# A second PSUM bank for the sums of prompt attention, and a later store of the prompt's result

## The edit

Prompt attention no longer takes its bank from the ring `ot`. Its units are numbered in order of time (0 to 31); the odd ones from unit 7 on use bank 7, all others bank 6. Unit 0 waits until the norm `s.0` has read its sums out of bank 6, unit 7 until the norm `s.a` has read its own out of bank 7. Units 1 to 6 wait for the multiplication of the unit before, those from unit 8 on for that of two units before. Apart from this, SyncE waits for the first product of unit 19 of the last up stage before it stores the prompt's result.

```diff
+        UNITS_P = [("p", seq, hp) for vb in range(4) for seq in range(4) for hp in (2 * vb, 2 * vb + 1)]
+
+        def bank_p(x):
+
+            i = UNITS_P.index(x)
+            return banks[7] if i >= 7 and i % 2 else banks[6]
...
                 def weigh(x):
                     _, seq, hp = x
-                    b = open_in(ot, x)
+                    b = bank_p(x)
+                    i = UNITS_P.index(x)
+                    if i == 0:
+                        pe.wait_ge(*LNV.of(("s.0", "post", 1)))
+                    elif i == 7:
+                        pe.wait_ge(*LNV.of(("s.a", "pre", 1)))
+                    else:
+                        pe.wait_ge(*OO.of(UNITS_P[i - 1 if i < 7 else i - 2]))
...
-                    act.activation(out=t, in_=ot.tile(x)[:, 256:512], func=AF.Ln).then_inc(*LNR.up(x))
+                    act.activation(out=t, in_=bank_p(x)[:, 256:512], func=AF.Ln).then_inc(*LNR.up(x))
...
-                    dve.tensor_tensor(out=qT_p[:, hp, seq * 256:(seq + 1) * 256], in0=ot.tile(x)[:, 0:256], in1=rec_p.tile(x),
+                    dve.tensor_tensor(out=qT_p[:, hp, seq * 256:(seq + 1) * 256], in0=bank_p(x)[:, 0:256], in1=rec_p.tile(x),
                                       op=ALU.mult).then_inc(*OO.up(x))
-                    ot.ended(x, OO, x)
                     rec_p.ended(x, OO, x)
...
+
+            sp.wait_ge(*MM.of(("u", "s.1", 19, 0)))
             for c in range(8):
                 for blk in range(2):
                     sp.wait_ge(*XUP.of(("p.1", blk, c)))
```

## The computation

```python
# prompt attention of the second layer, 32 sequences of 256 tokens, 16 heads of 64
sc = jnp.einsum('bqhd,bkhd->bhqk', qi, k).astype(jnp.float32) * scale
p = jax.nn.softmax(sc, axis=-1)
return jnp.einsum('bhqk,bkhd->bqhd', p.astype(v.dtype), v)
...
def _swiglu(h, w_gate, w_up, w_down):
    return (jax.nn.silu(h @ w_gate) * (h @ w_up)) @ w_down
...
    xp = xp + gt_fp * _rmsnorm(_swiglu(fp, ffn_w_gate[i], ffn_w_up[i], ffn_w_down[i]), g[3])
    xs = xs + gt_fs * _rmsnorm(_swiglu(fs, ffn_w_gate[i], ffn_w_up[i], ffn_w_down[i]), g[3])
```

## The kernel as it stood

| | before |
|---|---|
| median of 3 runs | 1400.18 us |
| the profiled execution, its own time | 1398.63 us |
| its span on the slowest core (core 2) | 1397.1 us |
| spans of the eight cores | 1386.0 to 1397.1 us |
| PE busy | 1259.0 us (90%) |
| ACT busy | 585.0 us (42%) |
| DVE busy | 505.1 us (36%) |
| PE in the chain that ended last | 74% |
| DMA in the chain that ended last | 9% |
| stores of the prompt's result, 8 of 512 KB, issue to landing (median) | 24.8 us |
| down loads into the extra buffers (`wdx`), 4 of 704 KB, issue to landing (median) | 36.6 us |
| other down loads (`wd`), 28 of 704 KB, issue to landing (median) | 7.4 us |

### Its profile

The page is one execution under the profiler, slowest core; times in us unless marked ns, Lnnn a source line. Parts: engine busy times, 40 slices in busy tenths (PEclk is TensorE's granted clock), DMA queues, the critical chain, the costliest instruction groups (busy, mean ns, idle before and its releaser), DMA issues.

```text
span 1397.1 us, 21998 instructions; the slowest of 8 cores (1386.0 to 1397.1 us)
## 1 busy us (share of the span) xinstructions
PE 1259.0 (90%) x7450; PEld 615.4 (44%) x7450; DVE 505.1 (36%) x904; ACT 585.0 (42%) x1078; POOL 129.3 (9%) x249
## 2 busy tenths in 40 slices
PE   1289899999999989999879999989899999999895
PEld 0144345444444445555434544644334444444342
DVE  0378771732200183210454330924244433017103
ACT  1577466631112363112467645744344214342121
POOL 1000100011100001101000000111111010101000
PEclk9999879999999999999999999999999999999997
DMA  9956953458865647855735543565365344939961
GB/s 176 242 138 153 151 141 61 75 98 146 150 109 93 102 77 125 142 86 93 138 77 116 132 86 58 101 99 87 65 118 91 57 76 78 164 62 175 212 109 60
DMA packets 48970, 157.85 MB, mean 113 GB/s; under 512 B 5953, under 2 KB 12129, under 8 KB 48610
## 3 DMA queue, kind: packets, MB, share of 16 engines
q0 software_dynamic: 34752, 124.17, 52.6%
q1 hardware_dynamic: 14114, 32.28, 6.9%
HBM read 265.91 MB, written 14.68 MB: 201 GB/s over the span
## 4 chain that ended last, share of the span: by engine, by line
PE 74%; DMA 9%; issue 6%; DVE 5%; ACT 5%; SPq 1%; DVEq 0%; POOL 0%; ACTq 0%; POOLq 0%
PE ps L445 32%; PE ps L484 17%; PE ps L509 5%; PE ps L622 5%; DMA w<-guW 4%; DMA Xp<-xT_p 3%; DVE tn L1307 2%; PE ps L639 2%; PE ps L403 1%; PE ps L567 1%; PE ps L532 1%; PE ps L392 1%; PE ps L413 1%; PE ps L672 1%; PE ps L593 1%
## 5 line engine op out<-in xcount | busy, mean ns | idle before, releaser
L445 PE MATMUL ps<-hT_p,w 128*128 128x512 bf16 x1408 | 323.4, 383 | 8.1 <-DMA w<-guW 7.6
L445 PEld LDWEIGHTS ps<-hT_p,w 128*128 128x128 bf16 x1408 | 132.6, 98 | 172.7 <-issue 26.1
L445 PE MATMUL ps<-hT_s,w 128*128 128x512 bf16 (+1 forms) x880 | 168.7, 348 | 11.9 <-DMA w<-guW 9.0
L961 ACT ACTIVATE sq<-ps 128x512 bf16<-128x512 f32 x112 | 64.0, 571 | 250.3 <-PE ps L484 202.2
L484 PE MATMUL ps<-act_p,wd 128*128 128x512 bf16 x704 | 157.2, 379 | 0.0
L982 ACT ACTIVATE sg<-ps 128x512 f32<-128x512 f32 (+1 forms) x110 | 61.3, 559 | 224.6 <-PE ps L445 224.4
L445 PEld LDWEIGHTS ps<-hT_s,w 128*128 128x128 bf16 x880 | 86.6, 99 | 88.7 <-issue 20.6
L484 PEld LDWEIGHTS ps<-act_p,wd 128*128 128x128 bf16 x704 | 68.6, 98 | 82.1
L1369 DVE TENSOR_TENSOR act_s<-sg,ps 128x512 bf16<-128x512 f32 (+1 forms) x66 | 40.1, 608 | 134.4 <-PE ps L445 129.7
L1179 ACT ACTIVATE pT_s<-ps 128x512 bf16<-128x512 f32 x112 | 60.7, 595 | 56.1 <-PE ps L737 30.5
L484 PE MATMUL ps<-act_s,wd 128*128 128x512 bf16 (+1 forms) x440 | 81.2, 342 | 2.1 <-DMA wd<-dW 2.0
(11 more groups left out here) (161 smaller groups left out, 1660.3 us busy)
## 6 DMA issues: line engine op xcount, KB each, us to landing
w<-guW POOLq DMA_DIRECT2D x77, 512.0 KB, 6.6
w<-adaW POOLq DMA_DIRECT2D x48, 512.0 KB, 8.7
wd<-dW POOLq DMA_DIRECT2D x28, 704.0 KB, 7.4
stage<-xtok_s SPq DMA_DIRECT2D x16, 512.0 KB, 22.0
w<-qkW POOLq DMA_DIRECT2D x16, 512.0 KB, 5.5
bm<-BM POOLq DMA_DIRECT2D x16, 384.0 KB, 6.4
wx<-guW POOLq DMA_DIRECT2D x11, 512.0 KB, 13.8
Xp<-xT_p SPq DMA_DIRECT2D x8, 512.0 KB, 29.6
```

Source lines behind the costliest of these rows:

```text
L445: m = pe.matmul(b[:, 0:w], lhsT=wt[:, half, dc], rhs=hT_t[g, blk][:, dc], start=dc == 0, stop=dc == 7)
L961: act.activation(out=t, in_=psum.tile(n)[:, 0:w], func=AF.Square).then_inc(*SQ.up(x))
```

## Measured

Run time went down by 1.3%.

The changed kernel takes 1380.37 us (median of 4 runs, 1377.89 to 1384.18), the kernel before, run beside it on the same chip, 1398.87 us (1397.4 to 1400.77). The ratio is 0.9869, with a 95% interval of 0.9842 to 0.9897: 18.5 us less, and surely faster by over 0.3%. The profiled execution is the slowest of the four, 1384.18 us, with a span of 1382.6 us on core 0. In some executions one die shows a lower granted clock and takes longer; they are left out of every median and ratio here, which leaves two executions (1399.95 and 1399.21 us) and no interval for the experiment that stores one half early.

The account below looks back on a forecast made before the run. The prediction took TensorE to bound both places, with weights also running out in the last up stage. It summed 12 us there and 3 us in attention to 15 us, giving 1385 us, 8 times in 10 between 1378 and 1393.

Parts of the forecast that it names:

- The waits in the last up stage come from the store, and 12 of 13.4 us come back: Last up stage: storing the prompt's result amid weight loads causes 13.4 us of waits and stretched matmuls; holding it returns 12.
- Matmuls stretched behind a wait are part of that price: Last up stage: the 13.4 us include matmuls slowed behind a wait, 5.88 us for a unit taking 3.46 undisturbed.
- The 16 DMA engines are fully busy because the store is in it: Last up stage: from 1265 us on the engines are full, because the 4 MB store is issued amid the weight loads.
- The loads of the last two down blocks would still land in time: Last down blocks: the only loads left beside the held store have about 24 us to land.
- The way to a slower kernel, 1412 us: Last two down loads need 36.6 us beside the store, some 12 us late, twice; slower by over 0.3%: chance 0.03.
- Attention gains 3 us: Prompt attention: of 6.0 us division waits some stay, one 1.5 us wait goes; 3 us counted, perhaps nothing.
- the term for attention: Prompt attention's part of the forecast sum: 3 us from division waits taken two units back.
- the one for the store: Last up stage's part of the forecast sum: 12 us from holding the store until unit 19.

## Looking back

### Why the prediction was right, and one size was off

The main cause of the 18.5 us is the store of the prompt's result. It had been sent, 4 MB of it, in the middle of the weight loads of the last up stage (22 units of sixteen matmuls, each with one load), and these loads have only a few us to spare. So the loads behind it came late, and TensorE waited for them. With the store alone held until unit 19 of that stage, and attention untouched, the kernel took 1388.68 us where it had taken 1403.17, ratio 0.9902, and the last up stage 81.4 us where it had taken 93.7. The smaller part is attention: with the two banks alone the kernel took 1396.31 us, ratio 0.9946.

**The waits in the last up stage come from the store, and 12 of 13.4 us come back: right.** On the core that the forecast was read from, seven units took 24.2 us instead of 37.6 us, so all 13.4 came back there. Over the eight cores the stage became 12.3 us shorter.

**Matmuls stretched behind a wait are part of that price: right, and the trace shows the clock in them.** TensorE's waits for weights in the stage summed to 9.2 us before (mean of the cores), and the stage lost 12.3 us. Of the other 3.1 us, 2.9 are units that ran slower behind a wait: 5.88 us for one unit against 3.62. The granted clock in that unit was 0.61 on its mean and 0.50, the lower level, in its first 2 us; between 1300 and 1325 us it was 0.86 on core 2 before and 1.00 after. The forecast named the stretched unit and not the clock. The Trainium skill, in "TensorE: Matmul & The Clock Gate", section "Part 1: The HAM clock gate", says that the clock has two levels, 1.2 and 2.4 GHz, and falls to the lower one when the engine has been idle. The trace agrees: every stretched unit of that stage stands behind a wait, and with no waits the clock stays at 1.00. A wait does not always do it: behind 1.72 us on core 2 the clock was 1.00, and behind 2.79 us on core 1 the unit kept its 3.61 us.

**"The 16 DMA engines are fully busy because the store is in it": the reading failed, the conclusion held.** The DMA share between 1265 and 1300 us is 1.03 with the store and 1.03 without it; the loads alone keep the engines at it, at 166 GB/s. What tells the cases apart is whose packets the engines carry. Between 1300 and 1325 us on core 2 the loads had 81.8% of the engines' time and the store 21.9% before; after, the loads have 101.9%. Over the 60 us from 1265 us on, the store's packets took 11.1 us of all 16 engines, and the loads fell 1.76 MB behind, an estimate of 10.6 us at their 166 GB/s. Two of the last up loads, which TensorE reaches 23.5 us after their issue if it doesn't wait, landed in 32.8 us before and in 20.1 after. So the loads had about 3 us to spare on this core, and the store made them 9 us late. Half of the store early cost about half: TensorE's waits for weights were 5.3 us, with all of it 9.2, with none 0, so it is the amount stored that counts; one profiled execution of each is too little to see the 3 us of slack in it. The Trainium skill, in "DMA: Bandwidth & Descriptors", section "Queues, rings and completion order", says that each DMA engine takes turns between the queues that have work for it. The shares of the two queues above agree with that. Whether the engines alone set the pace or the memory behind them too, no run here shows.

**The loads of the last two down blocks would still land in time: right.** The way to a slower kernel, 1412 us, was that these loads fall in with the moved store and take the 36.6 us that others had taken beside it. They did fall in with it, but landed in 9.5 us (median, core 2): issued at 1331.08 and 1335.83 us, they met the store and no longer the queue of up loads, and TensorE came to them at 1355.20 and 1360.16. The last down stage with the last sums takes 40.7 us in every kernel that was run, to a tenth.

**Attention gains 3 us: the mechanism was right, the size too small.** The attention stretch went from 161.7 to 156.2 us, 5.5 us, and to 154.9 with the banks alone. TensorE's waits for the division of the pair of heads before were taken as 6.0 us, and then half of it was written off, for the seven units that keep one bank and for waits that might take their place. Only 1.7 us of those 6.0 stayed, all in the first seven units, and no new wait came: the other waits of TensorE in the list are the same or shorter, by 1.2 us together. The cause is the wait and not the separation of banks: with two banks kept and each unit again made to wait for the division of the unit just before it, the stretch was 161.9 us and the gain in attention nil. A second bank is still needed for it, since the wait guards the bank in which the sums stand until VectorE has read them. The Trainium skill, in "PSUM — Partial Sum Buffer", section "PSUM bank collisions raise a hardware error", asks that accesses of different engines be guarded by semaphores for each bank and quadrant, or simply by bank; no run here tries it otherwise.

**The sum.** 12 and 3 us were forecast, 12.3 and 5.5 us were measured in the two stretches. The forecast of 1385 us was 4.6 us above the median of 1380.37. Of that, 1.3 us are its starting point (1400.18 us, where the kernel before has a median of 1398.87 with the fourth run), 2.5 us the term for attention and 0.3 the one for the store; the rest, under 1 us, is spread between runs. That the forecast of the store came out so close is in part luck: it was read from the timeline of one core in one execution, and the stage shortened by 9 to 15 us on single cores.

### What to carry to other kernels

A result that nobody waits for is not free to store at once: look at what the weight loads are doing then, and put the store behind the loads that have little time to spare. Here that cost nothing later: the two loads that still met the store landed in 9.5 us and had 24. A DMA share of 1.0 doesn't tell whether loads are late, because a queue kept full looks the same either way; look at the waits for loads, at the share of each queue, and at how long each load takes to land beside the time until it is needed. A wait of half a microsecond in each turn of a loop is worth a second buffer when one is idle, and its gain can be read beforehand: add up the waits in the turns that will have both buffers (4.3 us here on one core, and 5.5 us measured).

### What had not been expected of the hardware

A store of 4 MB beside saturated weight loads raised the rate from 163 GB/s (mean of the eight cores, from 10 us behind the stage's start to its end, with the store held and one bank) to 187 GB/s, and still cost 12.3 us of the stage. The queues' rows show why the rate is no measure: between 1300 and 1325 us on core 2 the store moved 2.07 MB in 21.9% of the engines' time, and the loads 3.41 MB in 81.8%, so a megabyte of these loads, whose weights the program holds as f32 in memory and as bf16 on the chip, takes over twice as much of the engines as a megabyte of the store. Here the engines' time is the better measure of what the store costs: 11.1 us for all of it, near the 12.3 us by which the stage grew. Whether the conversion is the reason for the difference between the two kinds of transfer, no run here shows.
